# One step of lead instead of two, and gate stores on ScalarE's queue, in the first expert stage of a hybrid decoder layer

## The edit

The buffers for the vectors and their halves go from three to two, and `high_part` runs one step ahead instead of two. The gate stores leave SP's list: ACT issues them itself, all four in a row directly behind the last copy of a tile's gates. On DVE the `add` of step n-1 moves ahead of the selection's pieces. `scale` of step n is written behind the Gelu of step n instead of at the head of step n+1. The array for tile 1's row sums is cleared together with that of tile 0, at the head of this stage, and no longer at the head of the next. One array moves in memory to free the place that the third buffer had taken.

```diff
-        u = [at(word, D), at(word + D, D), at(SUM0 + D, D)]; word += 2 * D
-        u_hi = at(word, 3 * D // 2).bitcast(F16).rearrange("p (s c n) -> p s c n", s=3, c=DC); word += 3 * D // 2
...
+        u = at(word, 2, D); word += 2 * D
+        u_hi = at(word, 2 * D // 2).bitcast(F16).rearrange("p (s c n) -> p s c n", s=2, c=DC); word += D
...
         def _(sp):
             for n in range(PK):
-                if n + 3 < PK:
+                if n + 2 < PK:
                     sp.wait_ge(lo_ready, n + 1)
-                    load_u(n + 3)
+                    load_u(n + 2)
...
                 sp.wait_ge(gelu_done, n + 1)
                 sp.dma_start(x["acts"][n], acts[:, n % 2, :]).then_inc(acts_stored[n % 2], 16)
-                for unit in UNITS:
-                    part = n - unit["step"] - 1
-                    if unit["last"] and 0 <= part < (1 if unit["tile"] == TT else STORES):
-                        sp.wait_ge(gates_copied, after_tile[unit["tile"]])
-                        store_gates(unit["tile"], part)
...
         def _(pool):
-            pool.memset(m["row_sums"][:, 0, :], 0.0).then_inc(sums_cleared, 1)
+            pool.memset(m["row_sums"], 0.0).then_inc(sums_cleared, 1)
...
         def _(dve):
+                for k in (TICKS[n - 1] if n else []):
+                    rows_of.add(dve, k)
                 for j in range(len(TILES)):
                     for at_step, piece in zip(TOP_STEPS[j], pieces(j)):
                         if at_step == n:
                             piece()
-                for k in (TICKS[n - 1] if n else []):
-                    rows_of.add(dve, k)
                 for k in TICKS[n]:
                     rows_of.dot(dve, k)
...
         def _(act):
             def high_part(n):
-                act.wait_ge(u_loaded[n % 3], 16 * (n // 3 + 1))
-                if n >= 3:
-                    act.wait_ge(u_done, n - 2)
-                act.mul(flat(u_hi[:, n % 3]), u[n % 3], W_SCALE).then_inc(hi_ready, 1)
+                act.wait_ge(u_loaded[n % 2], 16 * (n // 2 + 1))
+                if n >= 2:
+                    act.wait_ge(u_done, n - 1)
+                act.mul(flat(u_hi[:, n % 2]), u[:, n % 2, :], W_SCALE).then_inc(hi_ready, 1)
...
+                if unit["last"]:
+                    act.wait_ge(gates_copied, after_tile[unit["tile"]])
+                    for part in range(1 if unit["tile"] == TT else STORES):
+                        store_gates(unit["tile"], part)
...
             high_part(0)
-            high_part(1)
             for n in range(PK):
-                for k in (TICKS[n - 1] if n else []):
-                    rows_of.scale(act, k)
-                if n + 2 < PK:
-                    high_part(n + 2)
+                if n + 1 < PK:
+                    high_part(n + 1)
...
+                for k in TICKS[n]:
+                    rows_of.scale(act, k)
```

More of the change, by code:

```diff
@@ L1465, in expert_inputs @@
         picks = at(word, 3, P); word += 3 * P
-        gate = at(word, PH, 16); iota_i = at(word, P).bitcast(I32); word += P
+        gate = at(word, PH, 16); word += P
         den = at(word, 2, PH); word += 2 * PH
@@ L1481, in expert_inputs @@
         iota_ready = sem("iota_ready")
-        u_loaded = [sem(f"u_loaded{i}") for i in range(3)]
+        u_loaded = [sem(f"u_loaded{i}") for i in range(2)]
         hi_ready = sem("u_hi_ready")
@@ L1507, in load_u @@
             def load_u(e):
-                sp.dma_start(u[e % 3], x["u_feat"][e]).then_inc(u_loaded[e % 3], 16)
+                sp.dma_start(u[:, e % 2, :], x["u_feat"][e]).then_inc(u_loaded[e % 2], 16)
             def load_scores(j):
@@ L1513, in load_scores @@
                 sp.dma_start(top_in, x["scores"][:, TILES[j]]).then_inc(top_loaded, 16)
[L1515 to L1526, removed]
+            load_u(0)
+            load_u(1)
             load_scores(0)
@@ L1589, in product @@
             def product(n, between):
-                p, s = n % 2, n % 3
+                p = n % 2
                 pe.wait_ge(lo_ready, n + 1)
@@ L1597, in product @@
                         for k in range(2):
-                            last = pe.matmul(psum[:, 2 * p + k, 0:SLD], w[:, s, q, :], xs[:, q, k * SLD:(k + 1) * SLD],
+                            last = pe.matmul(psum[:, 2 * p + k, 0:SLD], w[:, p, q, :], xs[:, q, k * SLD:(k + 1) * SLD],
                                              start=q == 0 and w is u_hi and xs is x_hi,
@@ L1642, in low_part @@
             def low_part(n):
-                s = n % 3
+                p = n % 2
                 dve.wait_ge(hi_ready, n + 1)
-                dve.scalar_tensor_tensor(out=flat(u_lo[:, s]), in0=u[s], scalar=W_SCALE,
-                                         in1=flat(u_hi[:, s]), op0=ALU.mult, op1=ALU.subtract).then_inc(lo_ready, 1)
+                dve.scalar_tensor_tensor(out=flat(u_lo[:, p]), in0=u[:, p, :], scalar=W_SCALE,
+                                         in1=flat(u_hi[:, p]), op0=ALU.mult, op1=ALU.subtract).then_inc(lo_ready, 1)
             def pieces(j):
@@ L1836, in copy_gates, with store_gates @@
                              psum[:, 6 + g % 2, :].rearrange("p (t a) -> p t a", t=4)).then_inc(gates_copied, 1)
+                if unit["last"]:
+                    act.wait_ge(gates_copied, after_tile[unit["tile"]])
+                    for part in range(1 if unit["tile"] == TT else STORES):
+                        store_gates(unit["tile"], part)
+            def store_gates(tile, part):
+                if tile == TT:
+                    act.dma_start(x["gates"][:, :, TD - NS:TD].rearrange("a p n -> p a n"), gates[:, :, 0:NS])\
+                      .then_inc(gates_stored, 16)
+                else:
+                    at0 = (tile - 2) * P
+                    some = slice(part * PK // STORES, (part + 1) * PK // STORES)
+                    act.dma_start(x["gates"][some, :, at0:at0 + P].rearrange("a p n -> p a n"), gates[:, some, :])\
+                      .then_inc(gates_stored, 16)
             high_part(0)
-            high_part(1)
             for n in range(PK):
-                for k in (TICKS[n - 1] if n else []):
-                    rows_of.scale(act, k)
-                if n + 2 < PK:
-                    high_part(n + 2)
+                if n + 1 < PK:
+                    high_part(n + 1)
                 for unit in units_at(n + 1):
@@ L1858, in _ @@
                         act.activation(gate[0:rows], gate[0:rows], ACT.Exp).then_inc(exp_done, 1)
-            for k in TICKS[PK - 1]:
-                rows_of.scale(act, k)
+                for k in TICKS[n]:
+                    rows_of.scale(act, k)
 def expert_outputs(nc, x, m, windows_shifted, loaded):
@@ L1929, in _ @@
         def _(pool):
-            pool.memset(m["row_sums"][:, 1, :], 0.0).then_inc(cleared, 1)
             pool.memset(y_sum, 0.0).then_inc(cleared, 1)
@@ L1993, in _ @@
                 low_parts(k)
-            dve.wait_ge(cleared, 2)
+            dve.wait_ge(cleared, 1)
             for g in range(GROUPS):
```

3 lines of the change are left out of this document (2 added, 1 removed).

## The computation

```python
s1 = q1 . sub_keys[0];  s2 = q2 . sub_keys[1]          # 128 scores each
v1, i1 = top_k(s1, 16); v2, i2 = top_k(s2, 16)
cand = v1[:, None] + v2[None, :]                        # 16 x 16
sv, si = top_k(cand, 16)                                # 16 experts a head, 128 a token
e = i1 * 128 + i2 at si;  g = softmax(sv)
act = gelu(x . u[e]);  y = sum(g * act * v[e])          # 16384 experts of 1024 numbers
```

## Where the time went without the edit

| | |
|---|---|
| median of three runs | 3923.61 us (3909.44 to 3925.83) |
| the profiled execution, its own time | 3923.61 us |
| its span, first to last instruction | 3921.8 us |
| PE, DVE, ACT, POOL busy over the span | 90%, 65%, 34%, 24% |
| `expert_inputs`: products from - to | 1462.5 to 2815 us |
| steps in it | 128 |
| transfers of 512 KB `in_u_feat`, median to landing | 5.6 us |
| transfers of 2048 KB to `scratch_gates`, median to landing | 16.9 us |

### Profiler output for the unedited kernel

How to read it: one execution, slowest core, us unless ns; L and a number is a source line. 1 busy time by engine, 2 the same in 40 slices (tenths; PEclk the granted TensorE clock), 3 DMA queues, 4 the chain that set the end, 5 groups by cost and what they waited for, 6 DMA issues and landing times. The chain is left out here.

```text
span 3921.8 us, 54855 instructions
## 1 busy us (share of the span) xinstructions
PE 3540.6 (90%) x20369; PEld 2169.9 (55%) x20369; DVE 2538.1 (65%) x5057; ACT 1322.1 (34%) x2597; POOL 955.0 (24%) x1082
## 2 busy tenths in 40 slices
PE   7998999879799989889898887979599999999998
PEld 4666767418544655555455454545355555555554
DVE  4221222214422339999797887979688888888887
ACT  2000222214111002347556474747222222222222
POOL 0000000000000000357667684958311111111110
PEclk9998555785599999999898998989899999999998
DMA  3222900444031235575776858586988888888884
GB/s 151 85 86 104 329 3 0 190 180 139 25 145 35 91 107 186 205 218 204 257 236 222 277 192 265 197 258 212 375 320 293 294 293 294 293 294 293 293 294 171
DMA packets 272958, 794.71 MB, mean 203 GB/s; under 512 B 34609, under 2 KB 142257, under 8 KB 232785
## 3 DMA queue, kind: packets, MB, share of 16 engines
q1 hardware_dynamic: 235856, 523.16, 39.0%
q0 software_dynamic: 36864, 268.45, 19.5%
HBM read 660.86 MB, written 197.66 MB: 219 GB/s over the span
## 5 line engine op out<-in xcount | busy, mean ns | idle before, releaser
L1598 PE MATMUL psum<-arena 128*128 128x400 f16 x6144 | 1114.9, 341 | 40.1 <-DVE arena L1646 40.1
L1947 PE MATMUL psum<-arena 128*128 128x400 f16 x6144 | 1049.3, 332 | 26.7 <-DVE arena L1982 26.7
L1598 PEld LDWEIGHTS psum<-arena 128*128 128x128 f16 x6144 | 605.0, 100 | 477.1 <-DVE arena L1646 44.3
L1947 PEld LDWEIGHTS psum<-arena 128*128 128x128 f16 x6144 | 596.4, 97 | 479.5 <-DVE arena L1982 27.1
L1570 POOL TENSOR_SCALAR arena<-arena 128x128 f16<-128x128 f16 x800 | 632.1, 804 | 157.8 <-PE psum L1625 131.3
L112 POOL DMA_INDIRECT arena<-in_experts,arena x256 | 303.0, 1183 | 1287.7 <-DVE arena L145 1184.6
L145 DVE SCALAR_TENSOR_TENSOR arena<-arena 128x1024 f32<-128x1024 f32 x256 | 332.4, 1298 | 26.7 <-issue 17.3
L131 ACT ACTIVATE arena<-arena 128x1 f32<-128x1 f32 x256 | 51.3, 200 | 869.8 <-DVE arena L124 869.4
L1989 DVE TENSOR_TENSOR arena<-arena,psum 128x800 f32<-128x800 f32 x256 | 252.2, 985 | 116.4 <-PE psum L1947 116.4
L124 DVE CUSTOM_DVE_ANT_0 arena<-arena 128x1024 f32<-128x1024 f32 x256 | 312.4, 1222 | 11.8 <-DMA arena<-in_experts,arena 11.6
L1782 DVE TENSOR_SCALAR arena<-arena 128x128 f16<-128x128 f16 x800 | 237.5, 393 | 55.6 <-PE psum L1625 55.6
(11 more groups left out here) (233 smaller groups left out, 3824.8 us busy)
## 6 DMA issues: line engine op xcount, KB each, us to landing
arena<-in_u_feat SPq DMA_DIRECT2D x128, 512.0 KB, 5.6
arena<-in_experts SPq DMA_DIRECT2D x128, 512.0 KB, 5.1
scratch_acts<-arena SPq DMA_DIRECT2D x128, 400.0 KB, 3.5
scratch_gates<-arena SPq DMA_DIRECT2D x25, 2048.0 KB, 16.9
arena<-scratch_acts SPq DMA_DIRECT2D x128, 400.0 KB, 5.8
arena<-scratch_gates SPq DMA_DIRECT2D x128, 400.0 KB, 7.2
out_k_win_sample<-in_cache_k SPq DMA_DIRECT2D x32, 1022.0 KB, 29.5
out_v_win_sample<-in_cache_v SPq DMA_DIRECT2D x32, 1022.0 KB, 32.1
```

Source lines behind the costliest of these rows:

```text
L1598: last = pe.matmul(psum[:, 2 * p + k, 0:SLD], w[:, s, q, :], xs[:, q, k * SLD:(k + 1) * SLD], start=q == 0 and w is u_hi and xs is x_hi, s ...
L1947: last = pe.matmul(psum[:, 2 * (n % BANKS) + i, 0:SLD], w[:, s, k, q * P:(q + 1) * P], hs[:, s, k, i * SLD:(i + 1) * SLD], start=k == 0 an ...
```

## Measured

Change in run time: +5.9%.

The changed kernel takes 4148.4 us (median of four runs, 4140.67 to 4154.61) against 3919.2 (3909.44 to 3925.83): the ratio is 1.0586, with a 95% interval of 1.0555 to 1.0617. The forecast was 4150, with a range of 4050 to 4230.

What follows compares the result with a forecast made beforehand. DVE, nearly full in the hot steps, was taken as the bound, with stalls at six tile ends. 3923.6 us + 178 (lead) + 54 (stores' hold) - 6 (TT's store) = 4149.6, said as 4150; range 4050 to 4230.

Steps and rivals of the forecast that it cites:

- The pace before, the chain, its 1.55 us: Hot steps of `expert_inputs` take 10.2 us, DVE fullest; `dot`, `scale`, high half, `low_part` would idle DVE 1.55 us per step.
- The lead's 178 us: Losing one step of lead: 95 steps of 1.55 us, 147 us, plus 31 us for the Gelu; bounds 50 to 286.
- the Gelu on top: In half of 72 hot steps the chain starts at the product's end, adding 0.85 us each: 31 us.
- The hold's 30 us: At each full tile's end, three of ACT's four gate stores in a row held 10 us each; bounds 0 to 52.
- net 54: DVE idle 31 us per tile end replaces 22 us of stall: net 9 us, six times, 54 us lost.
- The 6 us for TT's store: TT's single gate store, moved from SP to ACT, holds nothing there and gains 6 us.
- The edits at nothing: The `add` ahead of the selection and the larger memset were each priced at 0 us.
- What was named as a sign: Profile signs: hot steps about 11.8 us, PE gaps some 25 us, three 10 us store issues per tile; clock under 0.9 refutes.
- ACT's queue does not swallow the stores: Rival: ACT's queue takes the stores without a hold, the lead still costs 178 us; 4060 us, chance 0.13.
- POOL did not cover the lead: Rival: POOL sets the hot pace, so the lost lead costs only 50 us; 4022 us, chance 0.12.
- faster: Rival: SP freed of stores ends the stall at six tile ends, gaining 131 us; 3843 us, chance 0.03.
- the clock falls: Rival: PE's idling drops its clock to 0.83 all through, 1.3 us more on 95 steps, +124 us; 4274 us, chance 0.10.

Runs made afterwards that it cites:

- the lead alone: The kernel before with two buffers and the high half one step ahead, gate stores still on SP: 4073.5 us, ratio 1.0398.
- the two kernels before with spread stores: The kernel before with gate stores on ACT, one per step behind the Gelu (3891.4 us), or the later three behind the high half (3887.8 us).

## Afterwards

### Why the prediction came out as it did

**The pace before, the chain, its 1.55 us.** As forecast: 1.57 us in the trace of after, a wait of `low_part` in every hot step, DVE no longer full. That it is the chain and not the lead in itself was shown for 115 of the 229 us by putting the high half ahead of the `scale`, which undoes nothing else (by the starts of the Gelus some 80 of it in ordinary steps, the rest around the tile ends), and the chain made 1.11 us longer cost 95 us with one step of lead and 7 with two.

**The lead's 178 us.** Measured 154 alone (158 with three buffers), and 176 where the `add` stands ahead of the selection as in the change (4074.1 - 3897.7). By steps: in the changed kernel the nine hot steps lost 17.8 us, 1.98 each, against 178/95 = 1.87 in the sum; with the lead alone the same nine lost 17.3 and the seven around the tile's end only 2.4. From the starts of all Gelus of that trace: steps 9 to 27 lost 37 us, 1.9 each, the six stretches of nine hot steps 100 us, 1.9 each, and the six stretches of seven steps around the tile ends 4 us in all. So the size per step was right, and the count was too large: 73 steps paid it, not 95. And the 31 us in it that I gave to "the Gelu on top" has another mechanism as well, which the prediction named (ACT's `low_hots`, which PE waits for) and did not price: late one-hots, copies late behind them, PE waiting 18.6 us, from 4.9, in nine steps for a PSUM bank.

**The hold's 30 us and net 54.** Two misses of opposite sign. The four issues take 23.05 us, the three held ones 6.4 to 9.1 each, not 10: even the shortest of the rows (9.46) was with other traffic beside it. The net of the stores is nevertheless +74 us, not 54 - 6 = 48: by the steps, 98.6 us around a tile's end against 85.8 with the lead alone, 12.8 more, where the sum had 9. DVE's idle time in these seven steps says where:

| | DVE idle | of it in the hold |
|---|---|---|
| before | 24.7 | |
| lead alone taken away | 26.8 | |
| changed | 39.2 | 21.5 |

The sum put 31 in place of 22. The hold was 21.5, but the other six steps kept 17.7 us, 13.8 of them waits for a high half, where the sum had nothing. With the stores on SP the stall there had absorbed the chain's cost, as assumed; the sum credited the end of the stall and did not let the chain come back. Behind a hold PE also starts again with matmuls of 0.32 us. The 6 us for TT's store came to under 1: steps 23 to 27, behind it, take 66.1 us with the lead gone and the store on SP, and 65.3 in the changed kernel.

**The edits at nothing.** For the memset and the `scale` it holds (the change with stores on SP equals the lead alone). For the `add` it holds where the lead is gone: there `low_part` waits for a later instruction of ACT, as the prediction says, and no `add` waits for a `scale`. With the lead there it is false: alone it gains 22 us, with the stores in a row on ACT it costs 39.

**What was named as a sign.** Hot steps 12.2 us, not 11.8; PE's gap 18.7, not some 25; three held issues per tile, as said, but 6.4 to 9.1 us each. No copy waits for the gate stores any longer, as said. The clock in the hot steps is 0.89, just under the 0.9 that I had set as a sign of being wrong: it fell behind PE's gaps of up to 7.6 us. What that alone cost was not separated. PE's busy time for the same instructions grew from 1184 to 1246 us over the stage, and from 87.1 (627 instructions) to 90.4 (623) in the nine hot steps, so slower matmuls are a part of the loss: 62 us if all of it were in the way, of 229.

**The rivals.** ACT's queue does not swallow the stores. POOL did not cover the lead. For "faster" the gain at the tile ends was sized 131 us; with the lead kept and the stores spread over the steps it was 28 to 32. For "the clock falls", it fell, to 0.88 over the stage, but not to 0.83 all through, and the 62 us above are half of that rival's 124.

### What to carry to other kernels

A step of lead between two engines is worth what the loop through both of them costs: look for the shortest way from an engine's last instruction of a step through the others back to its first of the next, and at what in it need not be there (here the `scale` ahead of the high half, 115 us). A transfer directly behind one of these 2 MB stores held the queue that issued it, ACT's for 6.4 to 9.1 us in the changed kernel and SP's for 9.5 to 13.3 in the earlier trace rows; such stores belong on a queue with nothing urgent, and where they must share one, spread out rather than in a row (110 us with one step of lead, 21 with two). Whether their size or their short runs make the hold was not tested. And what an edit costs depends on the others: the four stores in a row cost -7, 55 or 74 us, according to the lead and the place of the `add`. Time each edit alone and together, and look whether the kernels compared differ in anything else.

### What the runs showed of the hardware

The hold belongs to the issuing queue. In the kernel with one store per step behind the Gelu, SP issued a load while ACT stood in its 13.67 us hold (2036.23 to 2049.90):

```profile
2037.46 0.62 SPq L1508 DMA_DIRECT2D arena<-in_u_feat  x1
```

It took 0.62 us; behind its own stores it took 9.5 to 13.3. What else is in transfer still counts: the same store held its follower 6.4 to 9.1 us in the changed kernel, where the steps stood still meanwhile, and up to 13.9 and 15.8 us in the two kernels before with spread stores, where they went on beside it. The Trainium skill, DMA: Bandwidth & Descriptors, section Issuing engines are not separate DMA queues, says that all issuers' transfers run on the same engines and interleave, and that a second issuer saves only issue time, which is usually small beside the transfer. The first half fits the longer holds beside other traffic, but no run isolates it. On the second, the issue time was not small here: 23 us per tile for four stores in a row, and spreading the issues on the same queue was worth 110 us.
